# A neighbourhood-attention bias built by VectorE from a small mask tile instead of by GpSimd from wide selects

### Which function is being tuned?

```python
SEQ, D_MODEL, D_FF, GRID_W = 256, 1024, 2816, 64
C_HEADS, NA_ROWS, NA_COLS = 16, 8, 16

def swiglu(h, w_gate, w_up, w_down):                  # layer 0
    return (jax.nn.silu(h @ w_gate) * (h @ w_up)) @ w_down

# layer 1, neighborhood_attention, for each of the 4 grid rows r
qs = np.clip(qcol - NA_COLS // 2, 0, GRID_W - NA_COLS)
valid = (kc >= qs[:, :, None]) & (kc < qs[:, :, None] + NA_COLS)
dc_idx = np.clip(kc - qcol[:, :, None] + (NA_COLS - 1), 0, 2 * NA_COLS - 2)
dr = rs + jnp.arange(kh) - r + (NA_ROWS - 1)
bias = rpb[:, dr][:, :, dc_idx].transpose(0, 2, 3, 1, 4)
s = jnp.where(valid, s + bias.astype(jnp.float32)[None], -jnp.inf)

# end of each layer: p is the per-layer input
gate = jax.nn.sigmoid(rmsnorm(x, ple_norm_in[li]) @ ple_w_gate[li])
x = x + rmsnorm(gate * (p[li] @ ple_w_proj[li]), ple_norm_post[li])
```

### What was edited?

A 128x64 mask tile `cmask` is made by GpSimd while the table is loaded: 0 inside the band, -1e30 outside, with four selects of 64x48. The 32 reversed copies and the four wide selects on GpSimd are gone. VectorE makes `bias` in eight additions instead (`build_bias`), each over four heads and 1024 elements, which read `win` reversed and add `cmask` repeated; one stands at the end of each of the steps 3 to 10. For that, VectorE's loop over the steps is written out. The load of `p` waits for the eighth addition.

```diff
@@ -195,7 +195,8 @@
         ffs = sb("ffs", [P, 2, SEQ], F32, s1)
         ffh = [sb(f"ffh{i}", [P, 2, SEQ], F32R, s1) for i in range(2)]
         ffl = [sb(f"ffl{i}", [P, 2, SEQ], F32R, s1) for i in range(2)]
-        sb("space1", [P, 640], F32, s1)
+        sb("space1", [P, 640 - GRID_W], F32, s1)
+        cmask = sb("cmask", [P, GRID_W], F32, s1)
 
         bias = sb("bias", [P, C_HEADS, NT, SEQ], F32, s1)
         s1w = ExitStack()
@@ -295,7 +296,7 @@
                 "pt_done qkv_evac rbc_done rbc_used root_a root_b root_done rows_copied rows_turned "
                 "s_done scans_done second_gated selT_copied selT_done sel_built sig_done small_in sq_done "
                 "tab_in tab_out top_done top_exp turned unit_used vcol_ready vcol_t vrow_in "
-                "w_done wdt_hi_done wdt_in wdt_lo_done win_evac win_in win_masked wr_in wr_ready "
+                "w_done wdt_hi_done wdt_in wdt_lo_done win_evac win_in cmask_ready bias_made wr_in wr_ready "
                 "x_in x_ready xg_ready xs_copied xs_turned y_copied y_pe yhi ylo "
         ).split():
             S[n] = sem(n)
@@ -560,6 +561,17 @@
 
             pool.wait_ge(S["x_ready"], 4)
             pool.dma_start(tab[:, :], a["o_rpb"][0].rearrange("h r c -> h (r c)")).then_inc(S["tab_in"], 16)
+
+            link(pool.memset(cmask[:, :], 0.0))
+            for r in range(2):
+
+                v = cmask[r * GRID_W:(r + 1) * GRID_W, :]
+                link(pool.affine_select(out=v[:, NA_COLS:], in_=v[:, NA_COLS:], compare_op=ALU.is_ge, fill=NEG,
+                                        base=NA_COLS // 2 - 1 - NA_COLS, pattern=[[-1, GRID_W - NA_COLS]],
+                                        channel_multiplier=1))
+                pool.affine_select(out=v[:, :GRID_W - NA_COLS], in_=v[:, :GRID_W - NA_COLS],
+                                   compare_op=ALU.is_ge, fill=NEG, base=NA_COLS // 2,
+                                   pattern=[[1, GRID_W - NA_COLS]], channel_multiplier=-1).then_inc(S["cmask_ready"], 1)
             pool.wait_ge(S["tab_in"], 16)
             whole = tab[:, :]
             backwards = bass.AP(tensor=whole.tensor, offset=whole.offset + RPB_H - 1,
@@ -577,27 +589,7 @@
                 pool.dma_start(pin[li][:, :, :], a["p"][li, 0].rearrange("(t p) n -> p t n", p=P)).then_inc(S["p_in"], 16)
             load_gain(1)
             load_gain(2)
-            pool.wait_ge(S["win_in"], 16 * 4)
-            for t in range(NT):
-
-                for h in range(C_HEADS):
-                    base_ap = win[:, t, h, :]
-                    src = bass.AP(tensor=base_ap.tensor, offset=base_ap.offset + WIN - 1,
-                                  ap=[list(base_ap.ap[0]), [-RPB_W, 4], [-1, GRID_W]])
-                    ins = pool.tensor_copy(bias[:, h, t, :].rearrange("p (r c) -> p r c", c=GRID_W), src)
-            link(ins)
-            for r in range(2):
-
-                v = bias[r * GRID_W:(r + 1) * GRID_W, :, :, :].rearrange("p h t (r c) -> p (h t r) c", c=GRID_W)
-                link(pool.affine_select(out=v[:, :, NA_COLS:], in_=v[:, :, NA_COLS:], compare_op=ALU.is_ge, fill=NEG,
-                                        base=NA_COLS // 2 - 1 - NA_COLS,
-                                        pattern=[[0, C_HEADS * NT * 4], [-1, GRID_W - NA_COLS]], channel_multiplier=1))
-
-                ins = pool.affine_select(out=v[:, :, :GRID_W - NA_COLS], in_=v[:, :, :GRID_W - NA_COLS],
-                                         compare_op=ALU.is_ge, fill=NEG, base=NA_COLS // 2,
-                                         pattern=[[0, C_HEADS * NT * 4], [1, GRID_W - NA_COLS]], channel_multiplier=-1)
-                ins.then_inc(S["win_masked"], 1)
-            pool.wait_ge(S["win_masked"], 2)
+            pool.wait_ge(S["bias_made"], 8)
             load_p(0)
             load_gain(3)
             load_gain(4)
@@ -1371,12 +1363,28 @@
                 dve.wait_ge(S["ff_hi"], k(c + 1))
                 TT(ffl[b][:, :, :], ffs[:, :, :], ffh[b][:, :, :].bitcast(F32), ALU.subtract).then_inc(S["ff_lo"], 1)
 
+            def build_bias(n):
+
+                t, h0 = n // 4, 4 * (n % 4)
+                base_ap, m = win[:, t, h0, :], cmask[:, :]
+                src = bass.AP(tensor=base_ap.tensor, offset=base_ap.offset + WIN - 1,
+                              ap=[list(base_ap.ap[0]), [WIN, 4], [-RPB_W, 4], [-1, GRID_W]])
+                dst = bias[:, h0:h0 + 4, t, :]
+                out_ = bass.AP(tensor=dst.tensor, offset=dst.offset,
+                               ap=[list(dst.ap[0]), [NT * SEQ, 4], [GRID_W, 4], [1, GRID_W]])
+                each = bass.AP(tensor=m.tensor, offset=m.offset, ap=[list(m.ap[0]), [0, 4], [0, 4], [1, GRID_W]])
+                TT(out_, src, each, ALU.add).then_inc(S["bias_made"], 1)
+
             ff_evac(0, 0)
-            with dve.Fori(0, (FF_STEPS - 1) // 2) as it:
-                for b in range(2):
-                    for m in range(3):
-                        take_lo(U_FFN + 3 + 3 * b + m, it)
-                    ff_evac(1 + b, (1 + b) % 2, it)
+            for c in range(1, FF_STEPS):
+                for m in range(3):
+                    take_lo(U_FFN + 3 * c + m)
+                if c == 3:
+                    dve.wait_ge(S["cmask_ready"], 2)
+                    dve.wait_ge(S["win_in"], 16 * 4)
+                ff_evac(c, c % 2)
+                if c >= 3:
+                    build_bias(c - 3)
 
             def p_turned_lo(n):
                 dve.wait_ge(S["pT_hi_done"], n + 1)
```

### Where does the old version spend its time?

The page is one execution under the profiler, slowest core; times in us unless marked ns, Lnnn a source line. Parts: engine busy times, 40 slices in busy tenths (PEclk is TensorE's granted clock), DMA queues, the critical chain, the costliest instruction groups (busy, mean ns, idle before and its releaser), DMA issues.

```text
span 1780.1 us, 22896 instructions
## 1 busy us (share of the span) xinstructions
PE 1673.7 (94%) x8415; PEld 1413.7 (79%) x8415; DVE 1297.1 (73%) x1149; ACT 1071.9 (60%) x1020; POOL 121.5 (7%) x132
## 2 busy tenths in 40 slices
PE   6998888999798988999999999999999999999997
PEld 6987788998696777887887887887887887887875
DVE  4698558445544236888887888888888888888885
ACT  5555343345534335776776776777767767776764
POOL 3151048000000010000000000000000000000000
PEclk9996799999897577999999999999999999999999
DMA  8431274654354013998998998998997998998960
GB/s 300 142 124 48 73 206 142 210 181 163 131 167 141 1 54 130 365 367 284 374 364 285 365 366 292 368 365 292 366 366 284 365 341 319 367 329 319 368 253 24
DMA packets 201680, 445.14 MB, mean 250 GB/s; under 512 B 7182, under 2 KB 29946, under 8 KB 201642
## 3 DMA queue, kind: packets, MB, share of 16 engines
q1 hardware_dynamic: 199434, 437.34, 69.4%
q0 software_dynamic: 2208, 7.27, 1.6%
HBM read 443.51 MB, written 1.08 MB: 250 GB/s over the span
## 4 chain that ended last, share of the span: by engine, by line
PE 81%; DVE 11%; ACT 5%; issue 2%; DMA 1%; SPq 0%; DVEq 0%; POOL 0%; ACTq 0%
PE bank L1605 79%; DVE lo L1022 4%; ACT hi L641 2%; PE bank L2011 1%; PE bank L1925 1%; DVE kT L1321 1%; ACT xn L655 1%; DVE acc L1552 1%; DVE xn L1070 1%; DMA raw<-in_e_w_in 1%; ACT L641 1%; DVE cout L1229 0%; DVE x L1078 0%; ACT y_hi L966 0%; DVE G L1290 0%
## 5 line engine op out<-in xcount | busy, mean ns | idle before, releaser
L1022 DVE TENSOR_TENSOR lo<-raw,hi 128x2048 fp32r<-128x2048 f32 x415 | 968.3, 2340 | 250.6 <-ACT hi L641 250.2
L641 ACT ACTIVATE hi<-raw 128x2048 fp32r<-128x2048 f32 x415 | 793.8, 1918 | 386.6 <-PE bank L1605 384.5
L1605 PE MATMUL bank<-hi,he_hi 128*128 128x512 f32 x896 | 362.2, 404 | 18.2 <-DVE lo L1022 15.6
L1605 PE MATMUL bank<-hi,he_lo 128*128 128x512 f32 x896 | 356.4, 398 | 0.0
L1605 PE MATMUL bank<-lo,he_hi 128*128 128x512 f32 x896 | 355.8, 397 | 0.0
L1605 PEld LDWEIGHTS bank<-hi,he_hi 128*128 128x128 f32 x896 | 170.3, 190 | 65.3 <-DVE lo L1022 25.7
L1605 PEld LDWEIGHTS bank<-hi,he_lo 128*128 128x128 f32 x896 | 169.9, 190 | 40.2
L1605 PEld LDWEIGHTS bank<-lo,he_hi 128*128 128x128 f32 x896 | 170.3, 190 | 37.0
L1605 PE MATMUL bank<-hT_hi,hi 128*128 128x256 f32 x640 | 184.4, 288 | 5.7 <-DVE lo L1022 5.7
L1605 PE MATMUL bank<-hT_lo,hi 128*128 128x256 f32 x640 | 183.5, 287 | 0.0
L1605 PE MATMUL bank<-hT_hi,lo 128*128 128x256 f32 x640 | 183.4, 287 | 0.0
(11 more groups left out here) (389 smaller groups left out, 1751.1 us busy)
## 6 DMA issues: line engine op xcount, KB each, us to landing
raw<-in_o_w_exp_gate SPq DMA_DIRECT2D x112, 1024.0 KB, 5.1
raw<-in_o_w_exp_up SPq DMA_DIRECT2D x112, 1024.0 KB, 5.2
raw<-in_o_w_exp_down SPq DMA_DIRECT2D x112, 1024.0 KB, 4.9
raw<-in_e_w_in SPq DMA_DIRECT2D x16, 1024.0 KB, 6.4
raw<-in_o_w_qkv SPq DMA_DIRECT2D x12, 1024.0 KB, 5.1
raw<-in_e_w_ffn_gate SPq DMA_DIRECT2D x11, 1024.0 KB, 5.4
raw<-in_e_w_ffn_up SPq DMA_DIRECT2D x11, 1024.0 KB, 5.4
raw<-in_e_w_ffn_down SPq DMA_DIRECT2D x11, 1024.0 KB, 4.8
```

Source lines behind the costliest of these rows:

```text
L641: A(hi[u % SPLIT][:, :], raw[u % RAW][:, :], ACT.Copy).then_inc(S["hi_ready"], 1)
L1022: TT(lo[u % SPLIT][:, :], raw[u % RAW][:, :], hi[u % SPLIT][:, :].bitcast(F32), ALU.subtract).then_inc(S["lo_ready"], 1)
L1605: return pe.matmul(o, l, r, start=first, stop=last, skip_group_check=True)
```

### How long did it take before?

| what | value |
|---|---|
| time, median of 3 runs | 1781.05 us (1779.17 to 1782.1) |
| span of the profiled execution | 1780.1 us |
| busy over the span: PE, DVE, ACT, POOL | 1673.7, 1297.1, 1071.9, 121.5 us |
| chain that ended last: PE, DVE, ACT | 81%, 11%, 5% |
| PE busy in 286 to 296 us, in 296 to 306 us | 7.30, 6.87 of 10 us |
| granted TensorE clock in 276 to 286, 286 to 296, 296 to 306, 306 to 316 us | 1.00, 0.83, 1.00, 0.83 |
| the same two in each 10 us from 316 to 436 us | 10.00 of 10 us; 1.00 |
| 32 copies to `bias`; first select starts | 252.3 us on; 274.2 us |
| first and last start of the VectorE operation that reads `bias` | 560.1, 622.5 us |

### What happened to the run time?

New time over old: 0.9955, so close to no change.

| what | before | after |
|---|---|---|
| time, median | 1780.92 us | 1771.63 us |
| ratio, 95% interval | 1 | 0.9955 (0.9943 to 0.9967) |
| span of the profiled execution | 1780.1 us | 1767.0 us |
| busy: PE, DVE, POOL | 1673.7, 1297.1, 121.5 us | 1665.8, 1284.9, 71.9 us |
| VectorE's products of step 2 to those of step 10 | 146.29 us | 136.70 us |

A forecast was written before the change was run, and what follows sets the result against it. TensorE was taken to bound the dense feed-forward stage, at 17.08 us a step. The terms -9.7 + 2.5 = -7.2 us, with 0.5 us allowed for the clock, gave 1774.4 us, range 1770.5 to 1778.5.

The forecast's parts named there:

- The loss in the stage: Feed-forward steps 2 to 10: 146.3 us where eight steps of 17.08 make 136.6; removing wide selects regains 9.7 us.
- The eight additions on VectorE: Feed-forward stage, VectorE: 1.2 us each for 1024 elements; seven cost nothing, the eighth is on the path.
- The forecast's way to a slower kernel: VectorE's additions: reversed, repeated reads take say 5 us each, low parts and p come later, about 1785 us; slower 0.04.
- The load of `p` behind the eighth addition: End of feed-forward stage: p lands at about 428.8 or later, its turning had begun at 426.7; 2 to 3 us back.
- The clock after the new wait: TensorE's granted clock after waiting for p: 0.5 us allowed.
- The sum: Whole kernel: -9.7 + 2.5 = -7.2 us, with 0.5 us allowed for the clock; 1774.4 us predicted.

### Why was the prediction right?

**The main cause.** GpSimd's four wide selects held up VectorE, and VectorE held up TensorE. In the kernel before, three of VectorE's subtractions for the low parts of the weights, 2.29 us each when undisturbed, took 8.3 us each while the selects ran. TensorE went idle for 5.8 us, its granted clock fell to 0.83 on average in two stretches of 10 us, and the feed-forward steps from VectorE's product `ffs` of step 2 to that of step 10 took 146.29 us. In the kernel after they take 136.70: 9.6 us gained. With the same selects cut into four pieces each, and all else as before, these steps took 136.69 us although GpSimd worked longer (40 us against 29), and no subtraction lasted over 3.77 us. With the selects left out and the 32 copies kept they took 136.69 us as well. So what cost the time was that VectorE waits for a whole GpSimd instruction, and a single one took over 6 us.

The Trainium skill, SBUF — State Buffer, in the section "Who interferes with whom", states that a VectorE instruction with two inputs in SBUF contends with a GpSimd instruction that reads SBUF, and that one with at most one SBUF input, outside the modes that use both ports, does not. By that rule the trace agrees on both counts: the subtractions (both inputs in SBUF) went from 2.29 to 8.3 us, and the products with one input in a PSUM bank kept 0.75 us a pair under a select. The same page calls the shared port pair "an exclusive lock, not a bandwidth split", under "SBUF: two separate sides"; the cut selects agree, since the same elements in shorter instructions held a subtraction up by 1.5 us at most instead of 6.0.

**The loss in the stage** was forecast at 9.7 us, from eight steps at the undisturbed pace of 17.08 us. It was 9.6. Reading the loss as a difference of pace took in idle time and clock together. Priced singly they come to nearly the same, as an estimate from the rows of before: 5.8 us idle, and 3.4 us for 20 us at a granted clock of 0.83, together 9.2. In stretches of 2 us the clock stood at 0.50, the lower of its two levels (1.2 of 2.4 GHz), from 290 to 292 and from 308 to 310 us, each behind a gap in TensorE's work (286.6 to 289.3 and 303.4 to 305.8 us).

**The eight additions on VectorE** were estimated at 1.2 us each from rows of two other sizes, and seven of them at nothing, as they fall into waits for ScalarE. They took 1.22 us, reversed and repeated reads notwithstanding, and the steps kept their 17.09 us. The forecast's way to a slower kernel needed 5 us an addition, so it had no ground.

**The load of `p` behind the eighth addition** was forecast to give back 2 to 3 us, 2.5 in the sum. It gave back 1.95 us: from the products `ffs` of step 10 to the low part of turned `p` passed 7.91 us instead of 5.96. With the additions one step earlier it was 5.96 again, which shows the cause. The direction and the path were right; the term was 0.55 us too large. The forecast's own times, the addition over at 425.6 and 3.1 us for issue and landing, put `p` at 428.7 (it wrote 428.8), 2.0 us behind the start of the turning at 426.7; the other half microsecond had no row behind it. Measured, 3.25 us passed from the end of the addition to the landing (413.45 to 416.70).

**The clock after the new wait** was allowed 0.5 us. No such term can be told from the scatter. The way from the low part of turned `p` to the first score took 131.6 us, against 131.9 before and 131.6 to 133.0 in the other runs. The lowest granted clock of a 10 us stretch there was 0.72 (426 to 436 us), against 0.86 before (436 to 446 us). With the additions one step earlier this way took 132.7 us, so by the first score the late load had cost 0.8 us of its 1.95; whether the rest is regained or scatter stays open.

**The written-out loop** was given no term. With the loop of before written out and nothing else changed, the kernel took 1781.82 us against 1782.09, ratio 0.9999 (0.9985 to 1.0013): right.

**The sum** was -7.2 us and half a microsecond for the clock, which is -6.7 and 1774.4 us. The stages give -7.6: the 0.9 us between are the 0.55 us by which the load was put too high and the 0.5 us for the clock, which these stages don't hold, less 0.1 us of the loss. The timed ratio gives -8.0 (-5.9 to -10.2), and the median is 1771.63 us, 2.8 us under the forecast; what of this goes beyond the stages lies within the scatter. What stays open: the three other kernels without the loss (selects cut into pieces, selects left out, additions one step earlier) were 12 to 15 us faster than before by their ratios, where their stages give 9.6 to 9.7 us. Even the near ends of their intervals, 8.9 to 11.8 us, reach past the stages for two of the three. The granted clock over a whole execution goes the same way: its mean was 0.941 in the 13 runs of before and 0.944 to 0.945 in these three, and the two drops in the stage explain about 0.002 of that (3.4 of 1780 us). The rest lies in stretches that no change touched and that scatter by 5 us from one profiled execution to the next; it wasn't isolated.

### What carries over to other kernels?

Before GpSimd is given wide work beside VectorE, look at the longest single instruction, not at the sum: VectorE's operations with two SBUF inputs waited for whole GpSimd instructions that read SBUF, and four selects of over 6 us cost 9.6 us, while sixteen of 1.7 us cost the feed-forward steps nothing. Cutting the instruction was enough: that kernel took 1769.12 us, ratio 0.9927 (0.9911 to 0.9944), with VectorE's program as it was. If the work moves to VectorE, look at what waited for GpSimd's early end, since here a small load went onto the critical path and took 1.95 us back at that point. Measure such a loss by the pace of undisturbed steps of the same loop.

### What did the runs show of the hardware?

- When both had work queued, VectorE and GpSimd took turns, one instruction each: a subtraction of 128x2048 with both inputs in SBUF, 2.29 us alone, lasted 8.3 us beside selects of 6.25 us, and the selects lasted 8.1 to 8.2 us.
- A select of 64x6144 f32 took 6.25 us and one of 64x1536 1.69 us when they waited least. GpSimd's reversed copies of 128x256 took 0.40 us each at the median, 2.52 us at most, and they lengthened a subtraction to 2.50 us at most.
- VectorE read a source backwards with a repeated second one at 1.22 us for 128x1024 f32, on the line of plain operations (0.69 us for 512 elements, 2.29 for 2048).
